# Block selection between index sums, a one-tensor interval update, and SiLU through tanh in a sparse-attention layer

## What was changed

There are four edits. The selection of blocks for tile i (`select`) is cut into five parts, and from tile 5 on these and the two factor computations stand between the index sums of tile i + 1 instead of ahead of them; the transpose of the selection moves to the last DSA steps, the index pieces of later tiles begin three steps earlier, and `select` works in place in the compressed branch's own buffer. The interval update of `search_pass` takes two scalars and one tensor instead of one scalar and two tensors. `MIX_APART` goes from 5 to 2. From tile 7 on z is evicted twice, as tanh(z/2) into the joined place of `xn_b` and `hT_b` and as z/2 into that of x, and VectorE multiplies (1 + tanh) by z/2 after the ninth pass.

```diff
-MIX_APART = 5
+MIX_APART = 2
+SELECT_BETWEEN = 5
+TANH_FROM = 7
...
-    put(d0 - 1 if i_ == 0 else d0 + max(0, min(7, n_ - 3)), "nsT", i_, 0, 1)
+    apart_ = i_ >= SELECT_BETWEEN and nxt_
+    if not apart_:
+        put(d0 - 1 if i_ == 0 else d0 + max(0, min(7, n_ - 3)), "nsT", i_, 0, 1)
     at_ = d0
     if nxt_:
+        lead_ = 3 if i_ > SELECT_BETWEEN else 0
         for k_ in range(2 * nchunks(i_ + 1)):
-            at_ = min(d0 + k_, last_)
+            at_ = min(d0 - lead_ + k_, last_)
             put(at_, "idx", i_ + 1, k_ // 2, k_ % 2)
-    at_ = min(max(at_, s0 - 4), last_)
-    end_ = END["win", i_ + 1] - 2 if nxt_ else END["sel", i_] - 2
+    if not apart_:
+        at_ = max(at_, s0 - 4)
+    at_ = min(at_, last_)
+    end_ = END["win", i_ + 1] - 2 if nxt_ and not apart_ else END["sel", i_] - 2
...
+    if apart_:
+        first_.append(("nsT", i_, 0, 1))
...
-        xn_b = sbuf(es, "xnb", [128, 1024], BF16)
-        hT_b = sbuf(es, "hTb", [128, 8, 128], BF16)
+        xh = sbuf(es, "xhb", [128, 2048], BF16)
+        xn_b = xh[:, 0:1024]
+        hT_b = xh[:, 1024:2048].rearrange("p (a b) -> p a b", b=128)
+        zt = xh[:].bitcast(F32)
...
             def load_x2(j):
...
+                if j > TANH_FROM:
+                    e.wait_ge(v_z, j - TANH_FROM)
...
             def x_front(j):
...
+                if j > TANH_FROM:
+                    e.wait_ge(v_z, j - TANH_FROM)
...
             def read_out_job(key):
...
+                if kind == "z" and j >= TANH_FROM:
+                    act(zt.rearrange("p (a b) -> p a b", b=512), FF[:], AF.Tanh, scale=0.5)
+                    e.wait_ge(g_xn, j + 1)
+                    act(xt[:].rearrange("p (a b) -> p a b", b=512), FF[:], AF.Copy, scale=0.5).then_inc(a_F, 1)
+                    return
...
+            def gate_z(j):
+                e.wait_ge(a_F, READ["z", j, 0])
+                e.wait_ge(g_mix, j - 2)
+                stt(Zs[j % 3][:], zt, 1.0, xt[:], ALU.add, ALU.mult).then_inc(v_z, 1)
...
             def search_pass(j, it):
...
-                stt(thr[:, 0:1], thr[:, 2:3], widths[:, it + 2:it + 3], thr[:, 0:1], ALU.subtract, ALU.add).then_inc(v_ord, done.tick())
+                ts(thr[:, 0:1], thr[:, 2:3], widths[:, it + 2:it + 3], thr[:, 0:1], ALU.subtract, ALU.add).then_inc(v_ord, done.tick())
...
             for i in range(NQ):
                 if i >= 2:
                     residual(i - 2)
-                if i >= 1:
-                    global_factors(i - 1)
-                select(i)
-                local_factors(i)
+                between = i >= SELECT_BETWEEN and i + 1 < NQ
+                if not between:
+                    if i >= 1:
+                        global_factors(i - 1)
+                    for part in range(5):
+                        select(i, part)
+                    local_factors(i)
                 if i + 1 < NQ:
-                    index_scores(i + 1)
+                    chunks = nchunks(i + 1)
+                    for ch in range(chunks):
+                        index_scores(i + 1, ch)
+                        if between:
+                            if ch == 0:
+                                global_factors(i - 1)
+                            for part in range(5):
+                                if part * (chunks - 1) // 6 == ch:
+                                    select(i, part)
+                            if 5 * (chunks - 1) // 6 == ch:
+                                local_factors(i)
+                    mask_scores(i + 1)
                     bracket(i + 1)
                     for it in range(NIT):
                         search_pass(i + 1, it)
                         if i + 2 < NQ and it == 5:
                             gates(i + 2)
+                        if TANH_FROM <= i + 2 < NQ and it == 8:
+                            gate_z(i + 2)
                     mask_keys(i + 1)
...
             def mix_global(i):
...
+                if i >= TANH_FROM:
+                    e.wait_ge(v_z, i + 1 - TANH_FROM)
```

More of the change, by code:

```diff
@@ L335, in build @@
             big = junk8[:].bitcast(F32)
-            impn = SC[:, 0:512].rearrange("p (h j) -> p h j", j=64)
-            imp2 = SC[:, 512:640].rearrange("p (g j) -> p g j", j=64)
             gm, gm2 = big[:, 512:768], big[:, 768:1024]
@@ L428, in build @@
         g_mix = sem("g_mix")
+        v_z = sem("v_z")
         N_CONST = 4 * 16
@@ L975, in x_front @@
                     e.wait_ge(p_F, JOB["xT", j - 1, 0] + 1)
-                act(xn_b[:], xt[:], AF.Square, accum_out=st_b[:, 0:1]).then_inc(a_x2, 1)
+                if j > TANH_FROM:
+                    e.wait_ge(v_z, j - TANH_FROM)
+                act(xn_b, xt[:], AF.Square, accum_out=st_b[:, 0:1]).then_inc(a_x2, 1)
             def read_out_job(key):
@@ L994, in read_out_job @@
                 if kind == "xT":
-                    act(hT_b[:], T, AF.Copy).then_inc(a_F, 1)
+                    act(hT_b, T, AF.Copy).then_inc(a_F, 1)
                 elif kind == "qi":
@@ L1037, in evict @@
                         e.wait_ge(g_A, i)
+                        if kind == "cmp":
+                            e.wait_ge(v_nsel, 2 * i)
                     elif i >= 2 or kind == "sel":
@@ L1215, in gates, with index_scores, mask_scores @@
                 e.reciprocal(out=g[:], in_=g[:]).then_inc(v_G, 1)
-            def index_scores(j):
-                n = nkeys(j)
[L1220 to L1231, removed]
+            def gate_z(j):
+                e.wait_ge(a_F, READ["z", j, 0])
+                e.wait_ge(g_mix, j - 2)
+                stt(Zs[j % 3][:], zt, 1.0, xt[:], ALU.add, ALU.mult).then_inc(v_z, 1)
+            def index_scores(j, ch):
+                w = min(512, nkeys(j) - ch * 512)
+                scs = SC[:, ch * 512:ch * 512 + w]
+                for h in range(4):
+                    m = PAIR[j, ch, h // 2]
+                    rr = RR[m % 2][:, h % 2, 0:w]
+                    e.wait_ge(a_F, READ["idx", j, ch, h // 2])
+                    if h == 0:
+                        ts(scs, rr, wi[j % 2][:, 0:1], None, ALU.mult).then_inc(v_R, 1)
+                    else:
+                        e.wait_ge(v_R, 2 * m + h % 2)
+                        stt(scs, rr, wi[j % 2][:, h:h + 1], scs, ALU.mult, ALU.add).then_inc(v_R, 1)
+            def mask_scores(j):
+                n = nkeys(j)
                 e.wait_ge(v_R, 2 * (PAIR[j, nchunks(j) - 1, 1] + 1))
@@ L1287, in mask_keys, with select @@
                 ts(negd[:, 0:n], SC[:, 0:n], thr[:, 3:4], NEGM, ALU.is_lt, ALU.mult).then_inc(v_negd, 1)
-            def select(i):
+            def select(i, part):
                 oc = OH["cmp"][0][:, :, 64:128]
-                e.wait_ge(a_ev, CALL["cmp", i] + 1)
-                e.wait_ge(v_ord, done.n)
-                if i >= 1:
[L1295 to L1324, removed]
@@ new lines, in select @@
+                if part == 0:
+                    e.wait_ge(a_ev, CALL["cmp", i] + 1)
+                    e.wait_ge(v_ord, done.n)
+                    if i >= 1:
+                        e.wait_ge(v_negd, i + 1)
+                        e.wait_ge(v_cA, i)
+                        e.wait_ge(v_nsel, 2 * i)
+                    red(sm[:, 0:8], oc).then_inc(v_ord, done.tick())
+                    e.wait_ge(v_ord, done.n)
+                    ts(sm[:, 0:8], sm[:, 0:8], 1e-30, None, ALU.max).then_inc(v_ord, done.tick())
+                    e.wait_ge(v_ord, done.n)
+                    e.reciprocal(out=sm[:, 8:16], in_=sm[:, 0:8]).then_inc(v_ord, done.tick())
+                elif part == 1:
+                    e.wait_ge(v_ord, done.n)
+                    tt(oc, oc, sm[:, 8:16].unsqueeze(2).to_broadcast([128, 8, 64]), ALU.mult).then_inc(v_ord, done.tick())
+                elif part == 2:
+                    e.wait_ge(v_ord, done.n)
+                    red(imp[:], oc.rearrange("p (g r) j -> p g j r", g=2)).then_inc(v_ord, done.tick())
+                    e.wait_ge(v_ord, done.n)
+                    e.wait_ge(d_tab, 16 * (i + 1))
+                    tt(imp[:], imp[:], tab[:].unsqueeze(1).to_broadcast([128, 2, 64]), ALU.add).then_inc(v_ord, done.tick())
+                elif part == 3:
+                    e.wait_ge(v_ord, done.n)
+                    for g in range(2):
+                        e.max(out=m8[:, g, 0:8], in_=imp[:, g, :]).then_inc(v_ord, done.tick())
+                    for g in range(2):
+                        e.wait_ge(v_ord, done.n - 1)
+                        e.match_replace(out=oc[:, g, :], in_to_replace=m8[:, g, 0:8], in_values=imp[:, g, :],
+                                        imm_value=-3.0e38).then_inc(v_ord, done.tick())
+                else:
+                    for g in range(2):
+                        e.wait_ge(v_ord, done.n - 1)
+                        e.max(out=m8[:, g, 8:16], in_=oc[:, g, :]).then_inc(v_ord, done.tick())
+                    if i >= 1:
+                        e.wait_ge(p_F, JOB["nsT", i - 1, 0] + 1)
+                    for g in range(2):
```

(20 more changed lines are left out.)

## The program it belongs to

```python
proj = rms_norm(x, norm_gain) @ w_in      # q, k, v, gates, z_n, z_d, indexer
# group A (NSA): compressed, selected and window branches
o_cmp, p_cmp = compressed_branch(qn, kc_cmp, vc_cmp)
sel_idx = selection_indices(p_cmp)        # top 16 blocks of 64 keys
o_nsa = g0 * o_cmp + g1 * selected_branch(qn, ks, vs, sel_idx) + g2 * window_branch(qn, kw, vw)
o_nsa = o_nsa * silu(z_n)
# group B (DSA): the indexer picks 256 keys a query
score = sum_h(relu(qi_h @ ki.T) * wi_h)   # masked causally
o_dsa = attend(qd, kd, vd, top_k(score, 256)) * silu(z_d)
out = x + concat(o_nsa, o_dsa) @ w_out
```

## The kernel as it stood

| | before |
|---|---|
| time, median of 3 runs | 1624.78 us (1623.49 to 1626.86) |
| profiled execution: time; span of its slowest core | 1627.28 us; 1625.9 us |
| busy share of PE, DVE, ACT, POOL | 77%, 72%, 68%, 45% |
| chain that ended last, by engine | PE 35%, DVE 21%, ACT 16%, issue 14%, POOL 8% |
| table loads on ACT | 39, 50.0 us, 1283 ns each |
| PE busy and its granted clock, 1120 to 1390 us | 220.57 of 270 us, 0.94 |
| DVE and ACT busy, 1120 to 1390 us | 224.53 and 209.16 us |
| DVE in `index_scores` waiting for ACT's eviction (L1089) | 56.3 us |

### One profiled run, no edit

The page is one execution under the profiler, slowest core; times in us unless marked ns, Lnnn a source line. Parts: engine busy times, 40 slices in busy tenths (PEclk is TensorE's granted clock), DMA queues, the critical chain, the costliest instruction groups (busy, mean ns, idle before and its releaser), DMA issues.

```text
span 1625.9 us, 36401 instructions; the slowest of 8 cores (1615.1 to 1625.9 us)
## 1 busy us (share of the span) xinstructions
PE 1251.3 (77%) x11124; PEld 619.8 (38%) x11124; DVE 1177.4 (72%) x1918; ACT 1105.0 (68%) x1411; POOL 737.6 (45%) x854
## 2 busy tenths in 40 slices
PE   2676767766687788788888888888878888879896
PEld 1444444423233333333333333434334333344442
DVE  3777775268878887887879697887969779779400
ACT  2555553455566667777786878778687787787764
POOL 2568854777865655471726170522405225020201
PEclk9989997877888899889999999999999899898878
DMA  7555644210001100101010101010010000000001
GB/s 218 151 167 160 172 141 142 58 33 18 31 29 30 44 16 30 44 2 45 3 43 3 43 2 44 2 44 1 3 43 2 31 2 2 29 2 2 27 1 40
DMA packets 37607, 77.08 MB, mean 47 GB/s; under 512 B 6832, under 2 KB 16048, under 8 KB 37168
## 3 DMA queue, kind: packets, MB, share of 16 engines
q1 hardware_dynamic: 37424, 74.75, 15.3%
HBM read 66.34 MB, written 8.39 MB: 46 GB/s over the span
## 4 chain that ended last, share of the span: by engine, by line
PE 35%; DVE 21%; ACT 16%; issue 14%; POOL 8%; DMA 4%; DVEq 1%; SPq 1%; ACTq 0%; POOLq 0%
PE p_pp L609 17%; PE p_ff L609 10%; ACT s_ET L885 9%; DVE s_junk L1274 7%; PE p_oo L609 7%; DVE s_SC L1089 3%; ACT s_junk L885 3%; DMA s_wst<-wQ 2%; POOL s_ktmp2a L1407 2%; POOL s_ktmpb L1428 1%; POOL s_wQb L1400 1%; DVE s_kbufa L1081 1%; DVE s_krota L1081 1%; DMA s_xta<-x_all 1%; DVE s_thr L1089 1%
## 5 line engine op out<-in xcount | busy, mean ns | idle before, releaser
L885 ACT ACTIVATE s_ET<-p_pp 128x1024 bf16<-128x1024 f32 x644 | 650.4, 1025 | 144.1 <-PE p_oo L609 141.2
L1274 DVE TENSOR_SCALAR_CACHE_REDUCE s_junk<-s_SC,s_thr 128x512 uint8<-128x512 f32 (+14 forms) x165 | 429.7, 2604 | 18.9
L609 PEld LDWEIGHTS p_oo<-s_Vaug,s_ET 128*128 128x128 bf16 x4960 | 228.7, 102 | 176.5 <-issue 109.0
L609 PE MATMUL p_oo<-s_Vaug,s_ET 128*128 128x65 bf16 x4960 | 272.2, 200 | 7.8 <-ACT s_OcmpA L885 5.6
L1089 DVE SCALAR_TENSOR_TENSOR s_SC<-s_junk,s_wi,s_SC 128x512 f32<-128x512 bf16 (+1 forms) x213 | 171.0, 803 | 72.8 <-ACT s_junk L885 56.3
L609 PE MATMUL p_pp<-s_QnT,s_KT 64*128 64x512 bf16 x696 | 146.7, 415 | 69.9 <-ACT s_ET L885 67.4
L1428 POOL TENSOR_TENSOR s_OselA<-s_OselA,s_cfB 128x512 f32<-128x512 f32 x16 | 16.7, 1042 | 400.5 <-DVE s_SC L1081 253.3
L609 PE MATMUL p_pp<-s_i,s_negd 128*128 128x512 bf16 x544 | 176.5, 408 | 0.0
L885 ACT ACTIVATE s_junk<-p_ff 128x1024 bf16<-128x1024 f32 (+1 forms) x142 | 139.5, 982 | 49.3 <-PE p_ff L609 25.7
L609 PE MATMUL p_pp<-s_QdT,s_KT 64*128 64x512 bf16 x544 | 113.5, 407 | 71.3 <-ACT s_ET L885 59.3
L609 PE MATMUL p_ff<-s_wQb,s_hTb 128*128 128x512 bf16 (+1 forms) x640 | 153.1, 374 | 16.4 <-ACT s_hTb L885 13.3
(11 more groups left out here) (179 smaller groups left out, 2105.8 us busy)
## 6 DMA issues: line engine op xcount, KB each, us to landing
s_xta<-x_all SPq DMA_DIRECT2D x32, 512.0 KB, 4.4
s_wst<-wQ SPq DMA_DIRECT2D x32, 291.5 KB, 4.1
s_wst<-w SPq DMA_DIRECT2D x32, 256.0 KB, 3.8
s_xt<-x_own SPq DMA_DIRECT2D x16, 512.0 KB, 3.8
s_xr<-x_own SPq DMA_DIRECT2D x16, 512.0 KB, 3.8
y<-s_xr SPq DMA_DIRECT2D x16, 512.0 KB, 2.7
s_wst<-wO SPq DMA_DIRECT2D x16, 256.0 KB, 3.2
s_csa<-cs_all SPq DMA_DIRECT2D x32, 64.0 KB, 1.9
```

Of the source, the lines that this page charges most:

```text
L609: return e.matmul(out, lhsT=lhsT, rhs=rhs, start=start, stop=stop, skip_group_check=True)
L885: return e.activation(out=out, in_=in_, func=func, **kw)
L1274: e.tensor_scalar(out=junk8[:, 0:n], in0=SC[:, 0:n], scalar1=thr[:, 0:1], scalar2=None, op0=ALU.is_ge, op1=ALU.add, accum_out=thr[:, 1:2]) ...
```

## Measured

Faster: a run takes 0.64% less time than it did.

The changed kernel takes 1614.22 us (median of 21 runs, lowest 1610.75) beside 1626.86 us for the kernel before (lowest 1623.38). The ratio is 0.9936, with a 95% interval of 0.9916 to 0.9957: faster by 0.64%, about 10 us, where 19 us were forecast. The profiled execution took 1611.91 us, with a span of 1610.4 us.

A forecast was written before the change was run, and what follows sets the result against it. From tile 5 the coupled loop of TensorE and ScalarE was taken to bound the kernel, VectorE's mask being waited for only now and then. Gains 14 + 4 + 5 - 4 = 19 us gave 1606 us, range 1587 to 1624 us.

The forecast's parts named there:

- The gate, 14 us: Eviction of z: tanh removes two table loads, adds one eviction; 1.55 us saved for each of nine tiles, 14 us.
- tanh needs no load of its own: At the gates: tanh shares the exponential's table, so both loads go; otherwise about 1634 us; chance of slower 0.11.
- The clock, 4 us: After each gate: TensorE's shorter stand may keep its clock up, put at 4 us.
- The mask waits, at most 9.4 us, 5 us taken: TensorE's four mask waits: shorter update and spread block selection gain at most 9.4 us; 5 us taken.
- The charge, 4 us, for the gate's product on VectorE: New 1024-wide product on VectorE: about 1.6 us, nine times, 15 us; most fits into slack, 4 us charged.
- The shorter update, 1.3 us a tile: Bisection passes on VectorE: a 335 ns instruction becomes one like that of 214 ns, 165 times, about 1.3 us a tile.

## Afterwards

### Why the prediction was right in direction and forecast nearly twice the gain

**Main cause.** The move of block selection was booked as a gain and has a price: by itself it makes tiles 5 to 14, in which it and tanh act, about 10 us longer on TensorE, although tile 14 gets 7 us shorter in it (111.0 to 104.1 us). That takes back most of what the gates give. The gate (the eviction of z, through tanh instead of SiLU) takes 1.84 us of TensorE's standing out of each of nine tiles, but this counts only together with the move. Tiles 5 to 14 take 907.5 us with neither of the two, 906.6 us with tanh alone, 917.3 us with the move alone and 902.6 us with both (means of cores 0 to 3). So tanh is worth 0.9 us in the old order and 14.7 us in the new one, and both together 4.9 us.

In the old order TensorE, freed at the gates, ran into the mask of the next tile: its waits there rose from 9.9 to 21.2 us. Leaving out two of the eleven bisection passes in that order, so that the mask came sooner, took these waits to 1.7 us and the stretch from 906.6 to 877.1 us (means of eight cores; how much of this is the gates' saving was not separated). Part of the waits is VectorE's own new work, the product of (1 + tanh) and z/2, which makes each mask 1.31 us later. In tiles 6 to 11 the mask came 0.4 us ahead of the matmul that needs it, so six products, up to 7.9 us of the waits by this estimate, stand on the path there; no run took them out alone.

In the new order there is no wait for the mask, and 1.0 us instead of 13.7 us behind the selection's transpose. But TensorE's waits behind the eviction of index scores are 25.7 us instead of 10.2 us, those behind the compressed branch's eviction 10.0 us instead of 5.6 us, those behind the exponentials 112.0 us instead of 107.8 us, and 4.0 us for the mixed output are new (the move alone against none of the two, means of cores 0 to 3). Which part of the move raises them is open: starting the index pieces three steps earlier is not it (without that, the waits behind their eviction stayed at 25.7 us).

For the whole kernel, by the mean spans of cores 0 to 3: 1617.5 us before; 1611.7 us with the short update and `MIX_APART` = 2 alone (-5.8); 1621.0 us with the move added (+9.3); 1608.2 us with tanh added (-12.8). So the two large edits together bring 3.5 us, and more than half of these 9.3 us came with the two small ones. That the time came out inside the forecast range, 1587 to 1624 us, is thus partly luck: the small edits made up for some of what the move cost. The timed runs give some 10 us in all (ratio 0.9936, 0.9916 to 0.9957), and the small edits alone a median of 1618.65 us beside 1625.36 us, with too wide an interval (0.9929 to 1.0016) to fix their share. The forecast was 19 us.

**The gate, 14 us: right, given the move.** Saved were 1.84 us a gate, 16.6 us over nine, of which 12.8 us arrived (ratio 0.9936 with it, 0.9998 (0.9982 to 1.0015) without). That it arrived rests on the move; in the old order 0.9 us arrived in tiles 5 to 14. That tanh needs no load of its own was right: 39 loads became 21. The Trainium skill's page "ScalarE: Activation LUTs" (table sets) lists tanh in the exponential's set; the trace agrees.

**The clock, 4 us: wrong.** The pair of score matmuls after the shorter stand still took 0.59 us, against 0.61 us before, and the granted clock behind it was 0.50 (1.2 GHz) in both. TensorE's busy time in tiles 5 to 14 is 738.5 us with tanh and 739.8 us without, so 1.3 us is the most that shows.

**The mask waits, at most 9.4 us, 5 us taken: the step that failed.** The prediction read the waits of the old trace as a ceiling for what an earlier mask can give, and charged nothing for spreading block selection between the index sums. The waits hold only at the old pace: with tanh alone they are 21.2 us in tiles 5 to 14, and the move's service was to prevent these. The last tile's mask came in time, and tile 14 took 104.2 us instead of 110.4 us, near the 5 us taken. But the move also changes where TensorE's index pieces and transposes stand, and in the place of a gain of 5 us it measured a loss of about 10 us (some 17 us, with tile 14's 7 us taken out).

**The charge, 4 us, for the gate's product on VectorE: misplaced.** The product took 1.31 us, nine times. In the new order it cost nothing that shows: the masks of tiles 6 to 14 were ready 2 to 11 us ahead of the first score matmul that needs them. In the old order it stood on the path, as said above.

With measured sizes the sum is 12.8 us for the gate, 5.8 us for the update with `MIX_APART`, less 9.3 us for the move, in which tile 14's gain is already counted: 9.3 us. These are differences of four kernels in one order of adding, so they add up by construction; another order would share them out otherwise.

**The shorter update, 1.3 us a tile: half of it.** It saves 62 ns a pass, 0.7 us a tile, because the mean of 335 ns that the forecast started from was raised by a few long ones (below). What the update and `MIX_APART` = 2 gain together lies 1.3 us ahead of tile 5, 1.3 us in tiles 5 to 14 and 3.2 us behind them; the two were not separated in full. Setting `MIX_APART` back to 5 left the 2 to 3 us gained in tile 3 and made tile 4 2 us longer.

Not resolved by the timed runs: with tanh in, moved selection stands at 0.9936 (0.9916 to 0.9957) and selection in its old place at 0.9946 (0.9930 to 0.9962). That the move helps beside tanh rests on the traces alone, 3.7 us in tiles 5 to 14 and 5.4 us in the median span.

### What to carry to other kernels

A wait of 6 us in the trace is no ceiling for what making its releaser earlier is worth: it is measured at the old pace, and speeding the waiting engine can let it grow by much of what was gained (here by 11 us, of 16.6 us that the gates gave). Before a saving on the busiest loop is booked, read how early each product of the other engines arrives; where it comes just in time, book the saving only together with what makes that product earlier. And charge a change of order for both sides: the engine whose work is moved may be idle while the engine that feeds it isn't.

### What the runs showed of the hardware

The small update with two tensor operands on VectorE took 220 ns in the median and up to 1352 ns, and the long ones overlap work of GpSimd: of 165 on one core, the 60 that overlap none took 220 ns on average, the 105 that do 400 ns. Two lines of the timeline of the kernel before, GpSimd and VectorE:

```profile
1380.09 1.04 POOL L1428 TENSOR_TENSOR s_qr<-s_ktmpb,s_qrs 128x512 bf16<-128x512 f32 x1 [0.20 <-POOL s_ktmpb L1428]
...
1380.64 0.50 DVE L1089 SCALAR_TENSOR_TENSOR s_thr<-s_thr,s_widths 128x1 f32<-128x1 f32 x1
```

VectorE's ends at 1381.14 us, GpSimd's at 1381.13 us. With one tensor and two scalars the same update takes 272 to 275 ns whether GpSimd works or not: dearer by 52 ns when alone, cheaper on the mean. The Trainium skill's page "SBUF — State Buffer" (SBUF: two separate sides) says that a VectorE instruction with two SBUF inputs and a GpSimd one that reads SBUF lock a shared pair of ports against each other; these spans agree.

A change of ScalarE's table cost its 1.28 us and little more: at the gate of the kernel before, SiLU began 0.02 us after the load ended, and the next exponential 0.01 us after the second.
